# Thirteen leftover jobs of an mLSTM group, spread later over the inversion's steps and the recurrence

## The chip, the cores and the metric

The kernel runs on one core of one Trainium2 chip. The metric is device microseconds of one execution. The kernel before takes 1678.4 us, the median of 3 runs (1678.28 to 1679.74). The execution that was profiled took 1676.48 us; its span, from the first to the last instruction, is 1674.7 us. TensorE's clock has two levels here, 1.2 and 2.4 GHz; the profile gives it as a granted share of full speed, 0.5 or 1.0, and in a stretch with both something between.

## The reference, cut to what matters

Two layers. Each is a half-step SwiGLU FFN, a layer norm, a mixer, a layer norm, a second FFN and a norm. The mixer runs two head groups on one projection `p` and joins them by `w_out`. All is float32, for a prompt of 256 tokens (four chunks of 64) and eight sample sequences of eight tokens.

```
# _rwkv7: a matrix state per head, token by token
sa = einsum('bhvk,bhk->bhv', S, -kk_t)
S  = S * w_t + sa * (kk_t * a_t) + v_t * k_t
y  = einsum('bhvk,bhk->bhv', S, r_t)
# _mlstm: a matrix memory C [128 x 128] per head and sequence, a key sum n, chunk by chunk
h = num / max(|den|, exp(-m_t))
C = dec * C + einsum('bhs,bhsd,bhse->bhde', ws, kc, vc)
n = dec * n + einsum('bhs,bhsd->bhd', ws, kc)
h = normalised over the head; out = sigmoid(o_pre) * h
```

The kernel turns the RWKV recurrence into matrix form: per chunk a triangular matrix is inverted by doubling (the inversion), and then the four prompt chunks are run in order, each needing the state that the last one left (the recurrence).

## The kernel before, in words

Weights come in tiles of 512 KB through four slots `raw`, are split by ScalarE into a high part `whi` (L2100) and by VectorE into a low part `wlo` (L2212), and each product takes three passes on TensorE (L1904 to L1906). This fills most of the span. The change lies in the mixer between the projections `w_in` and `w_out`.

The order of every engine's work is written out by hand, and each engine works strictly in that order. The mixer's part that matters has two stages.

**The inversion.** `tensor_mixers` runs NSTEP = 27 steps, n = 0 to 26. In step n TensorE does `product(n)` (L674), then `grow(n-1)` (L686 and L690; from step 24 on L690 alone), then one `side` job (L636, L640 or L649), and then what tables put at that step. VectorE masks the product (`t1`, L1560), ScalarE copies the growth (L1066); four or five chunks take turns, so a step's result is wanted some steps later.

**The recurrence.** For each chunk c = 0 to 3 TensorE does r (L787), u (L800), s (L816) and y (L719, L825). VectorE adds r to a stored part (`rsb`, L1476), which u needs; VectorE and ScalarE each copy half of u (L1478, L1077), which s needs; VectorE makes the new state of s (L1485 or L1487) and its decayed form (`sdec`, L1491), and r of the next chunk needs the state. Between u and s, and between r and u, stand jobs of the samples: `side` 27 and L730 (128 matmuls of 16 columns) at the turn from c = 0 to c = 1, L739 in c = 1, L748 and L758 in c = 2, L768 and L772 in c = 3. Behind `sdec` VectorE does other work before the next `rsb`: `head_scaled` in c = 0 (L1412 to L1416), one `head_spread` in c = 1 and one in c = 2 (L1458 to L1468, six small instructions).

**The leftovers.** Thirteen jobs of the mLSTM group stand in the tuple LEFT. The C jobs 0 to 7 update the samples' memories: job i handles half of the sequences of head i // 2 by one matmul of 64 rows and 512 columns (L585) and four updates on VectorE (L1428). H 0, H 1 and H 2 turn the normalised heads of the three token tiles and multiply them by the output gate (L422 or L423, then L1434). N makes the key sums (L594; L1437, L1440, L1442), T turns them (L423; L1444).

```
LEFT = (("C", 0), ("C", 1), ("C", 2), ("C", 3), ("H", 0), ("H", 1), ("C", 4), ("C", 5), ("C", 6), ("C", 7),
        ("N", 0), ("T", 0), ("H", 2))
```

`left_over` is TensorE's part and `left_over_done` VectorE's. Job u writes bank 4 + u % 3, so it waits for job u - 3 on VectorE. A C job also needs the masked values that GpSimd makes (L1718); GpSimd waits for jobs 2, 4 and 10 of `left_mm` for its own next pieces (L1718 twice, L1730 once). C0, the samples' memories, lies in the four `raw` slots. SyncE stores each head as soon as its two C jobs are done (L1888), waits until all four are out, and only then starts the loads of `w_out` (L1846) into those slots. ScalarE splits the first three of them in c = 2 (L2100). It first waits for all thirteen leftovers and makes the high part of the mLSTM half (L1090), and VectorE then makes the low part (L1507), ahead of c = 3's `rsb`.

Of the kernel before, what the change touches and what calls it, by code (L numbers as in the profile page):

```python
# [44 lines left out]
def hymba_kernel(nc, I, O):  # L45
# [52 lines left out]
    with ExitStack() as ctx:  # L98
# [247 lines left out]
        NSTEP = sum(NLV)  # L346
# [78 lines left out]
        def heads4(b, at=0):  # L425
            return b[:, at * NJ * CH:(at + 1) * NJ * CH].rearrange("p (j v) -> p j v", j=NJ)
# [145 lines left out]
        NLEFT = len(LEFT)  # L572
# [189 lines left out]
        def samples_memory_after(pe, L, j):  # L762

            if j == 0:
                pe.wait_ge(left_done.sem, left_done.by(L, NLEFT))
            pe.wait_ge(memory_terms.sem, memory_terms.by(L, j + 1))
            for q, part in enumerate(PART):
                pe.matmul(bank[4 + j][part, :], uv[:, NPC, j, q, :], bktm[j][q], start=True, stop=False,  # L768
                          skip_group_check=True)
            for b in range(SB):  # L770
                for q, part in enumerate(PART):
                    last = pe.matmul(bank[4 + j][part, b * NA:(b + 1) * NA], s0[part, b, j, :],  # L772
                                     decay[part, b, j, :], start=False, stop=(b == SB - 1), skip_group_check=True)
            last.then_inc(ss_mm.sem, 1)

        def recurrence(pe, L):

            for c in range(NPC):
                if c == 0:
                    pe.wait_ge(x_copied.sem, x_copied.by(L, NSTEP))  # L780
                    pe.wait_ge(side_copied.sem, side_copied.by(L, ENDS))
                    rhs = yr[:, slot(0), :, :]
                else:
                    pe.wait_ge(s_ready.sem, s_ready.by(L, c))
                    for j in range(NJ):
                        for part in PART:
                            last = pe.matmul(bank[0][part, j * NA:(j + 1) * NA], ar[part, j, c, 0, :],  # L787
                                             state[part, c % 2, j, :], start=True, stop=True)
                    last.then_inc(r_mm.sem, 1)
                    if c == 1:  # L790
                        samples_memory_products(pe, L)
                    if c == 2:
                        samples_u(pe, L)
                    if c == 3:
                        samples_memory_after(pe, L, 0)
                    pe.wait_ge(r_ready.sem, r_ready.by(L, c))
                    rhs = rsb[:, :, :]
                for j in range(NJ):
                    for part in PART:
                        last = pe.matmul(bank[1][part, j * NA:(j + 1) * NA], xti[part, c, j, :], rhs[part, j, :],  # L800
                                         start=True, stop=True)
                last.then_inc(u_mm.sem, 1)
                if c == 0:
                    side(pe, L, NSIDE - 1)
                    left_over(pe, L, NLEFT - 2)
                if c == 1:
                    samples_r(pe, L)
                    left_over(pe, L, NLEFT - 1)
                if c == 2:
                    samples_y(pe, L)  # L810
                if c == 3:
                    samples_memory_after(pe, L, 1)
                pe.wait_ge(u_ready.sem, u_ready.by(L, 2 * c + 2))
                for j in range(NJ):
                    for q, part in enumerate(PART):
                        last = pe.matmul(bank[0][part, (NJ + j) * NA:(NJ + j + 1) * NA], bkt[c][:, j, q, :],  # L816
                                         uv[:, c, j, q, :], start=True, stop=True)
                last.then_inc(s_mm.sem, 1)
                if c:
                    pe.wait_ge(y_ready.sem, y_ready.by(L, c))  # L820
                last = own_part_of_y(pe, bank[2], c)
                if c:
                    for j in range(NJ):
                        for part in PART:
                            last = pe.matmul(bank[2][part, j * NA:(j + 1) * NA], ar[part, j, c, 1, :],  # L825
                                             state[part, c % 2, j, :], start=False, stop=True, skip_group_check=True)
                last.then_inc(y_mm.sem, 1)

            samples_memory_after(pe, L, 2)
            samples_memory_after(pe, L, 3)  # L830
            pe.wait_ge(y_ready.sem, y_ready.by(L, NPC))
            for half, chunks_ in enumerate(((NPC, 0, 1, 2), (3,))):
                pe.wait_ge(yn_ready.sem, yn_ready.by(L, half + 1))
                for j in range(NJ):
                    for c in chunks_:
                        for part in PART:
                            last = pe.matmul(bank[j][part, c * CH:(c + 1) * CH], yr[part, slot(c), j, :],
                                             ident[part, part], start=True, stop=True)
            last.then_inc(y_back.sem, 1)

            pe.wait_ge(sw_ready.sem, sw_ready.by(L, 1))
            for j in range(NJ):
                for part in PART:
                    last = pe.matmul(bank[4][part, j * NA:(j + 1) * NA], state[part, NPC % 2, j, :],
                                     ident[part, part], start=True, stop=True)
            last.then_inc(ss_mm.sem, 1)

        def tensor_mixers(pe, L):
# [15 lines left out]
            for n in range(NSTEP):  # L864
# [13 lines left out]
                for u in range(NLEFT):  # L878
                    if LEFT_AT[u] == n:
                        left_over(pe, L, u)  # L880
# [3 lines left out]
        NUM_AT = (7, 12)  # L884
        SCORES_AT = (9, 14)
        HEAD_AT = (17, 18, 19, 20)
        LEFT_AT = (21, 21, 22, 22, 23, 23, 24, 24, 25, 25, 26, NSTEP, NSTEP)


        def rwkv_tile_previous(act, L, t):  # L890
# [579 lines left out]
        def vector_recurrence(dve, L, split_lo):  # L1470
            tt, stt = dve.tensor_tensor, dve.scalar_tensor_tensor

            for c in range(NPC):
                if c:
                    dve.wait_ge(r_mm.sem, r_mm.by(L, c))
                    tt(rsb[:, :, :], heads4(bank[0]), yr[:, slot(c), :, :], ALU.add).then_inc(r_ready.sem, 1)  # L1476
                dve.wait_ge(u_mm.sem, u_mm.by(L, c + 1))
                dve.tensor_copy(uv[PART[0], c, :, 0, :], heads4(bank[1])[PART[0]]).then_inc(u_ready.sem, 1)  # L1478
                if c == 2:
                    dve.wait_ge(samples_mm.sem, samples_mm.by(L, 3))  # L1480
                    dve.tensor_copy(uv[PART[0], NPC, :, 0, :], heads4(bank[3])[PART[0]]).then_inc(us_ready.sem, 1)
                dve.wait_ge(s_mm.sem, s_mm.by(L, c + 1))
                if c == 0:
                    dve.wait_ge(ends_left.sem, ends_left.by(L, 32))
                    last = dve.tensor_copy(state[:, 1, :, :], heads4(bank[0], 1))  # L1485
                else:
                    last = tt(state[:, (c + 1) % 2, :, :], sdec[:, :, :], heads4(bank[0], 1), ALU.add)  # L1487
                last.then_inc(s_ready.sem, 1)
                if c + 1 < NPC:
                    dve.drain()  # L1490
                    tt(sdec[:, :, :], state[:, (c + 1) % 2, :, :],  # L1491
                       bcast(dlast[:, :, c + 1:c + 2], 2, NA), ALU.mult)
                    dve.drain()
                if c == 0:
                    left_over_done(dve, L, NLEFT - 2)
                    head_scaled(dve, L, 1)
                if c == 1:
                    left_over_done(dve, L, NLEFT - 1)
                    dve.wait_ge(y_ready.sem, y_ready.by(L, 1))
                    head_spread(dve, slot(0))  # L1500
                    dve.wait_ge(samples_mm.sem, samples_mm.by(L, 2))
                    tt(rsb_s[:, :, :], heads4(bank[3]), yr[:, slot(NPC), :, :], ALU.add).then_inc(rs_ready.sem, 1)
                if c == 2:
                    dve.wait_ge(y_ready.sem, y_ready.by(L, 2))
                    head_spread(dve, slot(1))
                    dve.wait_ge(yb_hi.sem, yb_hi.by(L, 1))
                    tt(xl[:, NJ:KT, :], og[:, :, :], xh[:, NJ:KT, :].bitcast(F32), ALU.subtract).then_inc(  # L1507
                        yb_split.sem, 1)
# [29 lines left out]
        def vector_mixers(dve, L, split_lo):  # L1538
# [16 lines left out]
            for n in range(NCH, NSTEP):  # L1555
# [19 lines left out]
                for u in range(NLEFT):  # L1575
                    if LEFT_AT[u] == n:
                        left_over_done(dve, L, u)
            vector_recurrence(dve, L, split_lo)

        LOGS_AT = (5, 10, 15)  # L1580
# [832 lines left out]
```

## Time and profile before

| | us |
|---|---|
| median of 3 runs | 1678.4 |
| the profiled execution | 1676.48 |
| its span | 1674.7 |
| TensorE matmul busy | 1562.3 (93%) |
| VectorE busy | 866.8 (52%) |
| ScalarE busy | 659.8 (39%) |
| GpSimd busy | 406.0 (24%) |
| chain that ended last: TensorE, VectorE, ScalarE | 83%, 7%, 4% |

The chain of waits follows the work that ended last back to the start: a piece of it is time that an engine spent while everything after it was waiting. A piece's time is what it adds to the end, so matmuls that overlap appear there with less than their own length. A row of the timeline has the start, the length of the group, the engine, the line, what it writes and reads, and in brackets how long the engine stood idle before it and who released it. PE is TensorE, DVE VectorE, ACT ScalarE, POOL GpSimd, SPq SyncE's DMA queue. Each bass matmul in float32 shows as two matmul records.

### The profile page before, as it was taken

Reading aid. Unit: us, or ns where it says so; the run is one execution under the profiler, and the core shown is the slowest. Engines: PE = TensorE matmul, PEld = TensorE weight load, DVE = VectorE, ACT = ScalarE, POOL = GpSimd, SP = SyncE. Lnnn points to the kernel's source line nnn. Section 1 sums busy time; section 2 is a strip of 40 time slices with the busy share of each in tenths; the row PEclk is TensorE's granted clock in tenths of the full one; section 3 lists DMA queues with packets and bytes.
Section 4 is the critical chain, followed back from the end, with each engine's and each line's share of the span. In section 5 each row is a group of like instructions: output and inputs, shape, how many; then the busy total and the mean of one; then the engine's idle time right before and its main releaser. Section 6 shows DMA issues by size and latency. Waiting matters only on the chain.

```text
span 1674.7 us, 34803 instructions
## 1 busy us (share of the span) xinstructions
PE 1562.3 (93%) x13868; PEld 1497.5 (89%) x13868; DVE 866.8 (52%) x1347; ACT 659.8 (39%) x1067; POOL 406.0 (24%) x427
## 2 busy tenths in 40 slices
PE   7999999989997799999899999999999977999994
PEld 7999998988976699999799999889878776999993
DVE  4444336675455564444464444467734566544434
ACT  4333335746332443333343333366353235333332
POOL 6222542013130332221052231011032213222111
PEclk9999999989997899999999999999899898999997
DMA  7554552432131445544355554344410432555430
GB/s 200 150 150 150 153 150 79 124 101 54 28 100 52 129 130 148 149 150 151 101 145 150 149 162 153 89 114 114 112 31 3 111 105 83 169 150 150 151 101 32
DMA packets 307200, 197.75 MB, mean 118 GB/s; under 512 B 7516, under 2 KB 282320, under 8 KB 307096
## 3 DMA queue, kind: packets, MB, share of 16 engines
q1 hardware_dynamic: 303512, 189.64, 39.1%
q0 software_dynamic: 3584, 6.62, 1.6%
q8 instruction: 77, 1.26, 0.3%
q14 instruction: 27, 0.22, 0.0%
HBM read 187.46 MB, written 8.78 MB: 117 GB/s over the span
## 4 chain that ended last, share of the span: by engine, by line
PE 83%; DVE 7%; ACT 4%; issue 2%; POOL 1%; DVEq 1%; POOLq 1%; ACTq 0%; DMA 0%
PE bank L1904 23%; PE bank L1905 22%; PE bank L1906 22%; DVE wlo L2212 1%; PE bank L674 1%; POOLq L2357 1%; PE bank L690 1%; PE bank L585 1%; PE bank L423 1%; PE bank L686 1%; PE bank L1975 1%; PE bank L561 1%; POOL xl L2336 1%; PE bank L1977 1%; PE bank L1968 1%
## 5 line engine op out<-in xcount | busy, mean ns | idle before, releaser
L1904 PE MATMUL bank<-xh,whi 128*128 128x320 f32 x2016 | 634.6, 315 | 30.5 <-POOL xl L2366 25.6
L2212 DVE TENSOR_TENSOR wlo<-raw,whi 128x1024 fp32r<-128x1024 f32 x340 | 428.9, 1264 | 421.7 <-ACT whi L2100 421.1
L1905 PE MATMUL bank<-xl,whi 128*128 128x320 f32 x2016 | 630.1, 313 | 0.0
L1906 PE MATMUL bank<-xh,wlo 128*128 128x320 f32 x2016 | 629.7, 312 | 0.0
L2100 ACT ACTIVATE whi<-raw 128x1024 fp32r<-128x1024 f32 x340 | 359.3, 1059 | 566.3 <-PE bank L1906 562.5
L1904 PEld LDWEIGHTS bank<-xh,whi 128*128 128x128 f32 x2016 | 385.1, 191 | 37.5 <-issue 34.3
L1905 PEld LDWEIGHTS bank<-xl,whi 128*128 128x128 f32 x2016 | 385.3, 191 | 0.5
L1906 PEld LDWEIGHTS bank<-xh,wlo 128*128 128x128 f32 x2016 | 384.9, 191 | 0.0
L2346 POOL TENSOR_TENSOR hl<-scratch,hh 128x320 f32 x88 | 146.1, 1661 | 436.0 <-DVE scratch L2265 436.0
L1904 PE MATMUL bank<-hh,whi 128*128 (+1 forms) x704 | 218.4, 310 | 0.7 <-ACT vec L2136 0.7
L1906 PE MATMUL bank<-hh,wlo 128*128 (+1 forms) x704 | 217.2, 309 | 0.0
L1905 PE MATMUL bank<-hl,whi 128*128 (+1 forms) x704 | 217.2, 309 | 0.0
L1904 PEld LDWEIGHTS bank<-hh,whi 128*128 128x128 f32 x704 | 132.3, 188 | 1.3 <-ACT vec L2136 1.0
L1905 PEld LDWEIGHTS bank<-hl,whi 128*128 128x128 f32 x704 | 132.3, 188 | 0.3
L1906 PEld LDWEIGHTS bank<-hh,wlo 128*128 128x128 f32 x704 | 132.3, 188 | 0.0
L2264 DVE TENSOR_TENSOR hh<-scratch,bank 128x320 f32 (+1 forms) x88 | 42.9, 487 | 121.4 <-PE bank L1906 118.8
L2366 POOL TENSOR_TENSOR xl<-x,xh 128x320 fp32r<-128x320 f32 x48 | 46.8, 975 | 203.9 <-DVE x L2245 203.9
L391 POOL TENSOR_TENSOR gbias<-ones 1x1 f32<-1x1 f32 x10 | 13.6, 1363 | 210.2 <-DVE scratch L1203 133.5
L1066 ACT ACTIVATE z<-bank 128x512 f32<-128x512 f32 (+1 forms) x54 | 27.9, 516 | 93.0 <-PE bank L690 92.3
L2105 ACT ACTIVATE scratch<-z 128x320 f32<-128x320 f32 x48 | 20.8, 471 | 70.7 <-DVE z L2219 70.7
L2118 ACT ACTIVATE xh<-z,vec 128x320 fp32r<-128x320 f32 x48 | 31.4, 654 | 43.6 <-DVE z L2241 43.6
L2265 DVE TENSOR_TENSOR scratch<-scratch,bank 128x320 f32<-128x320 f32 x88 | 42.2, 480 | 0.0
(362 smaller groups left out, 1569.3 us busy)
## 6 DMA issues: line engine op xcount, KB each, us to landing
raw<-in_ffn_wg SPq DMA_DIRECT2D x88, 512.0 KB, 3.8
raw<-in_ffn_wu SPq DMA_DIRECT2D x88, 512.0 KB, 3.8
raw<-in_ffn_wd SPq DMA_DIRECT2D x88, 512.0 KB, 3.6
raw<-in_w_in SPq DMA_DIRECT2D x60, 512.0 KB, 3.8
raw<-in_w_out SPq DMA_DIRECT2D x16, 512.0 KB, 5.3
raw<-in_state_C SPq DMA_DIRECT2D x8, 512.0 KB, 6.1
out_s_C<-raw SPq DMA_DIRECT2D x8, 512.0 KB, 3.5
ring<-in_state_wkv POOLq DMA_DIRECT2D x2, 1024.0 KB, 8.5
```

Of the source, the lines that this page charges most:

```text
L1066: act.activation(xx[:, c, lo:hi, :, :].rearrange("p x j s -> p (x j s)"), bank[2 + n % 2][:, lo * NJ * CH:hi * NJ * CH], ACT.Copy).then_in ...
L1904: pe.matmul(out, w_hi, hi, start=start, stop=False)
L1905: pe.matmul(out, w_hi, lo, start=False, stop=False)
L1906: return pe.matmul(out, w_lo, hi, start=False, stop=stop)
L2100: act.activation(whi[:, slot, :], raw[:, slot, :], ACT.Copy).then_inc(hi_ready.sem, 1)
L2105: act.activation(sq[:, o, :], z[:, o, :], ACT.Square).then_inc(sq_ready.sem, 1)
L2118: act.activation(xh[:, o, :], z[:, o, :], ACT.Identity, scale=g, bias=b).then_inc(xh_ready.sem, 1)
L2212: dve.tensor_tensor(wlo[:, slot, :], raw[:, slot, :], whi[:, slot, :].bitcast(F32), ALU.subtract).then_inc(lo_ready.sem, 1)
L2264: dve.tensor_tensor(out, silu[:, s, :], bank[d % RS][:, 0:T], ALU.mult)
L2265: dve.tensor_tensor(hval[:, s, :], silu[:, s, :], bank[d % RS][:, 0:T], ALU.mult).then_inc(up_done.sem, 1)
L2346: pool.tensor_tensor(at(hl), hval[:, k % 2, :], at(hh).bitcast(F32), ALU.subtract).then_inc(hl_done.sem, 1)
L2366: pool.tensor_tensor(xl[:, o, :], x[:, o, :], xh[:, o, :].bitcast(F32), ALU.subtract).then_inc(x_ready.sem, 1)
```

## The change

The table LEFT_AT, which gives each leftover its step, is stretched. Entries of NSTEP + c mean chunk c of the recurrence, and the two loops there, on TensorE and on VectorE, now read the table; before, one job stood at c = 0 and one at c = 1. The order of the thirteen is the same.

| | before | after |
|---|---|---|
| step 21 | C 0, C 1 | C 0 |
| step 22 | C 2, C 3 | C 1 |
| step 23 | H 0, H 1 | C 2 |
| step 24 | C 4, C 5 | C 3 |
| step 25 | C 6, C 7 | H 0 |
| step 26 | N | H 1 |
| c = 0 | T | C 4, C 5 |
| c = 1 | H 2 | C 6, C 7, N |
| c = 2 | | T, H 2 |

```diff
@@ TensorE, recurrence(), between u and s of chunk c
                 if c == 0:
                     side(pe, L, NSIDE - 1)
-                    left_over(pe, L, NLEFT - 2)
                 if c == 1:
                     samples_r(pe, L)
-                    left_over(pe, L, NLEFT - 1)
                 if c == 2:
                     samples_y(pe, L)
                 if c == 3:
                     samples_memory_after(pe, L, 1)
+                for u in range(NLEFT):
+                    if LEFT_AT[u] == NSTEP + c:
+                        left_over(pe, L, u)
                 pe.wait_ge(u_ready.sem, u_ready.by(L, 2 * c + 2))
@@ the table
-        LEFT_AT = (21, 21, 22, 22, 23, 23, 24, 24, 25, 25, 26, NSTEP, NSTEP)
+        LEFT_AT = (21, 22, 23, 24, 25, 26, NSTEP, NSTEP, NSTEP + 1, NSTEP + 1, NSTEP + 1, NSTEP + 2, NSTEP + 2)
@@ VectorE, vector_recurrence(), behind sdec of chunk c
+                for u in range(NLEFT):
+                    if LEFT_AT[u] == NSTEP + c:
+                        left_over_done(dve, L, u)
                 if c == 0:
-                    left_over_done(dve, L, NLEFT - 2)
                     head_scaled(dve, L, 1)
                 if c == 1:
-                    left_over_done(dve, L, NLEFT - 1)
                     dve.wait_ge(y_ready.sem, y_ready.by(L, 1))
```

TensorE in chunk 1 of the recurrence, from L730's end to s (L800 is u, L739 a samples' job, L423 the job H 2, L816 s); before:

```order
L800 MATMUL bank<-scratch,z 64x64 [waits r_ready]
L800 MATMUL bank<-scratch,z 64x64 x7
L739 MATMUL bank<-ident,scratch 64x64 [waits s0sum_ready]
L739 MATMUL bank<-ident,scratch 64x64 x7
L423 MATMUL bank<-ident,ring 128x64 [waits h_ready,left_done]
L423 MATMUL bank<-ident,ring 128x64 x3
L816 MATMUL bank<-scratch 64x64 [waits u_ready]
L816 MATMUL bank<-scratch 64x64 x7
```

The same place after; L585 is a C job, L594 the job N, and s is now L817:

```order
L800 MATMUL bank<-scratch,z 64x64 [waits r_ready]
L800 MATMUL bank<-scratch,z 64x64 x7
L739 MATMUL bank<-ident,scratch 64x64 [waits s0sum_ready]
L739 MATMUL bank<-ident,scratch 64x64 x7
L585 MATMUL bank<-scratch,ring 128x512 [waits vmask_ready,left_done] x2
L594 MATMUL bank<-bmask,ring 128x8 [waits left_done]
L594 MATMUL bank<-bmask,ring 128x8 x3
L817 MATMUL bank<-scratch 64x64 [waits u_ready]
L817 MATMUL bank<-scratch 64x64 x7
```

C 6, C 7 and N stand ahead of chunk 1's s in place of H 2.

VectorE in chunk 1, from the new state (L1487) to the next `rsb` (L1476); L1434 is the job H 2, L1458 to L1468 `head_spread`; before:

```order
L1487 TENSOR_TENSOR scratch<-scratch,bank 128x256 [waits s_mm]
L1491 TENSOR_TENSOR scratch<-scratch 128x256
L1434 TENSOR_TENSOR scratch<-bank,scratch 128x4x64 [waits left_mm]
L1458 TENSOR_REDUCE scratch<-scratch 128x4 [waits y_ready]
L1460 TENSOR_SCALAR scratch<-scratch 128x4
```

The same place after (the lines of VectorE's loop are one or two further down); L1429 are the updates of a C job, L1438 to L1443 the job N:

```order
L1488 TENSOR_TENSOR scratch<-scratch,bank 128x256 [waits s_mm]
L1492 TENSOR_TENSOR scratch<-scratch 128x256
L1429 SCALAR_TENSOR_TENSOR raw<-raw,ring,bank 128x128 [waits left_mm]
L1429 SCALAR_TENSOR_TENSOR raw<-raw,ring,bank 128x128 x3
L1429 SCALAR_TENSOR_TENSOR raw<-raw,ring,bank 128x128 [waits left_mm]
L1429 SCALAR_TENSOR_TENSOR raw<-raw,ring,bank 128x128 x3
L1438 COPY scratch<-scratch 128x4 [waits left_mm]
L1441 TENSOR_TENSOR scratch<-scratch,ring 128x32
L1443 TENSOR_TENSOR scratch<-scratch,bank 128x32
L1459 TENSOR_REDUCE scratch<-scratch 128x4 [waits y_ready]
L1461 TENSOR_SCALAR scratch<-scratch 128x4
```

Eleven instructions stand between `sdec` and `head_spread` where one stood.

## Rows read from the trace of the kernel before

**Rows 1.** The page: span, and busy time by engine

```profile
PE 1562.3 (93%) x13868; PEld 1497.5 (89%) x13868; DVE 866.8 (52%) x1347; ACT 659.8 (39%) x1067; POOL 406.0 (24%) x427
```

**Rows 2.** Stretches: length; busy PE, PEld, DVE, ACT, POOL; PEclk; DMA share; GB/s

```profile
481.34:493.34 12.00, 11.52 (x225) 8.67 (x224) 10.19 (x36) 3.42 (x8) 0.00 (x0) 1.00 0.60 168
493.34:520.76 27.42, 23.68 (x494) 21.42 (x495) 13.19 (x32) 7.10 (x14) 9.56 (x8) 0.75 0.37 97
...
1312.97:1341.69 28.72, 23.68 (x495) 21.29 (x495) 13.08 (x32) 7.54 (x14) 9.57 (x8) 0.76 0.35 93
```

**Rows 3.** Chain of waits, layer 0, inversion: start, us, engine, tile, line

```profile
487.34 1.91 PE bank L585 x4
...
491.26 0.98 PE bank L594 x8
```

**Rows 4.** Chain of waits, layer 0, recurrence, c=0 to c=3

```profile
494.96 0.21 PE bank L423
...
495.82 0.44 DVE scratch L1485
...
496.98 3.83 PE bank L730 x128
500.81 0.93 PE bank L800 x16
...
502.62 1.89 PE bank L423 x8
504.51 1.07 PE bank L816 x16
...
506.62 0.42 DVE scratch L1434
...
509.36 0.34 DVE scratch L1502
...
510.42 0.61 PE bank L800 x16
```

**Rows 5.** Timeline, layer 0, VectorE and GpSimd

```profile
481.01 1.29 DVE L1434 TENSOR_TENSOR scratch<-bank,scratch 128x512 f32<-128x512 f32 x2 [0.90 <-PE bank L422]
...
489.18 2.14 DVE L1428 SCALAR_TENSOR_TENSOR raw<-raw,ring,bank 128x128 f32<-128x128 f32 x8
...
492.65 0.19 DVE L1442 TENSOR_TENSOR scratch<-scratch,bank 128x32 f32<-128x32 f32 x1
...
495.22 1.90 POOL L1730 TENSOR_TENSOR z<-scratch,bmask 128x1024 f32<-128x1024 f32 x1
...
496.33 1.07 DVE L1491 TENSOR_TENSOR scratch<-scratch 128x256 f32<-128x256 f32 x1
...
497.48 0.28 DVE L1444 COPY scratch<-bank 36x128 f32<-36x128 f32 x1
...
498.76 0.41 DVE L1476 TENSOR_TENSOR scratch<-bank,scratch 128x256 f32<-128x256 f32 x1
...
506.12 0.43 DVE L1491 TENSOR_TENSOR scratch<-scratch 128x256 f32<-128x256 f32 x1
...
518.88 1.49 DVE L1507 TENSOR_TENSOR xl<-scratch,xh 128x1280 fp32r<-128x1280 f32 x1 [0.33 <-ACT xh L1090]
```

**Rows 6.** Stretches of layer 0 for TensorE's clock; columns as in rows 2

```profile
500.70:504.40 3.70, 3.70 (x43) 3.50 (x41) 0.42 (x1) 0.98 (x2) 3.12 (x5) 0.50 0.81 209
...
507.30:510.70 3.40, 1.53 (x51) 1.39 (x48) 2.34 (x8) 0.38 (x1) 0.00 (x0) 0.99 0.00 2
510.70:516.60 5.90, 5.06 (x86) 4.52 (x84) 2.02 (x5) 0.65 (x2) 0.00 (x0) 0.50 0.01 3
```

**Rows 7.** Timeline, layer 0: loads of w_out, and their first use

```profile
494.86 3.76 SPq L1846 DMA_DIRECT2D raw<-in_w_out  x4
...
518.74 2.95 ACT L2100 ACTIVATE whi<-raw 128x1024 fp32r<-128x1024 f32 x3
```

**Rows 8.** The page, DMA issues: KB each, us to landing

```profile
raw<-in_w_out SPq DMA_DIRECT2D x16, 512.0 KB, 5.3
```

## The prediction

> **What bounds the kernel now.** The page of busy times comes first: TensorE works 93% of the span and no other engine over 52% [rows 1], so what counts is what lies on TensorE's path. Then the stretches of the mixer [rows 2]. In layer 0's steps 24 to 26, the first row, TensorE is busy 11.52 of 12.00 us at full clock and VectorE 10.19. In layer 0's recurrence, from u of c = 0 up to u of c = 3, the second row, TensorE is busy 23.68 of 27.42 us at a clock of 0.75, VectorE 13.19. So the inversion is bound by TensorE, and the recurrence is neither full nor fast. Who sets its pace the chain of waits tells [rows 4]: it passes from TensorE to VectorE and back in every chunk. After s of c = 1 it stays on VectorE, from the state through H 2's update (L1434) and `head_spread` to L1502, and only then goes back to TensorE. The question for each moved job is whether it falls into a wait of its engine. On TensorE the jobs stand between u and s. There the wait is only for the copies of u, and a samples' job fills it already. TensorE's true wait, at 507.3 to 510.7, where 1.53 of 3.40 us are busy [rows 6], stands behind r of c = 2, and no job is put there.
>
> **The inversion gives back.** C 4 to C 7 leave it: a pair is 1.91 us of the chain, twice 3.82 [rows 3]. N leaves: 0.98 [rows 3]. H 0 and H 1 stay, only later. Together 4.80. Can VectorE follow the shorter steps? Steps 24 to 26 shrink by 2.8 us to some 9.2. VectorE's load there goes from 10.19 [rows 2] down by two pairs of updates (4.28) and N (TensorE's part ends at 492.24 and VectorE's at 492.84, so some 0.55), and up by C 3 (half of 2.14) and H 0, H 1 (1.29) [rows 3, 5]: 7.7 us. It fits. Placing them in order, the last mask comes some 0.15 us late, behind `head_means`, C 3, `head_spread` and H 0; an estimate. Gain 4.65 us.
>
> **c = 0.** C 4 and C 5 stand ahead of s, behind `side` 27 that already covers the copies of u: +1.91, as in the inversion [rows 3]. T leaves: -0.21 [rows 4], some 0.25 with its second half. +1.65.
> On VectorE two pairs of four updates are queued behind `sdec`, and behind them `head_scaled` and `rsb`, for which u of c = 1 waits. TensorE has L730 beside it. Before, `rsb` starts at 498.76 [rows 5], 2.94 after the state copy's start at 495.82; u starts 4.99 after it, at L730's end [rows 4]. The updates add 2.14, T's copy leaves (0.28), so `rsb` starts at +4.80 and ends at +5.2: 0.2 to 0.3 too late. But `sdec` took 1.07 us here and 0.43 in c = 1 [rows 5]; in c = 0 GpSimd's L1730 ran beside it, until 497.12. Now s is 1.65 later against GpSimd's start, so `sdec` comes behind it and takes 0.43. `rsb` then ends at +4.6, and L730 hides all. I take 0, with 0.3 as the other end. The GPSIMD Engine Reference of the Trainium skill (Specifications) says that GpSimd shares its SBUF interfaces with VectorE and collides with instructions with two SBUF inputs; by that the updates, which read one of their tensors from PSUM, are not slowed.
>
> **c = 1, TensorE.** C 6, C 7 and N stand ahead of s, H 2 leaves. The clock decides the size. From 500.7 to 504.4 it is 0.50 [rows 6], and H 2 took 1.89 [rows 4] where N, eight matmuls on weights of the same shape, took 0.98 at full clock. At full clock: +1.91 + 0.98 - 1.89 = +1.0. At half clock no row shows a C pair. Its columns stream without a gap, so I double it: 3.8, and N 1.89: +3.8. I take the pair at half clock and the clock back at full for N and s: 3.8 + 0.98 - 1.89 = +2.9, less some 0.4 that s (1.07) gains: +2.5.
>
> **c = 1, VectorE.** This is the side that the chain passes through. Between `sdec` and `head_spread` stood H 2's update, 0.42 [rows 4]. Now 2.14 + 0.55 [rows 5]: +2.3, and TensorE waits all of it. Queued behind are L1502 and `rsb`, on which u of c = 2 hangs.
>
> **c = 2.** TensorE waits 2.3 us longer before it, so the clock should be at 0.50 not only from 510.7 [rows 6] but for u too: 0.93 in c = 1 against 0.61 [rows 4]: +0.3. T and H 2 stand ahead of s: H 2 at half clock 1.89, T 0.3: +2.2 (at full clock 1.2). VectorE gets T and H 2, 0.28 + 0.42, ahead of `head_spread` and L1507; before L1507 it waited 0.33 us for ScalarE [rows 5], which is not delayed with it, so between 0.37 and 0.7: +0.5.
>
> **Hidden.** The loads of `w_out` start after the last store of C0, so after C 7's update. Before, 3.5 us lay between the updates' end (491.3) and the first load (494.86), and ScalarE needed the first tile at 518.74 [rows 5, 7]. C 7's update now ends near 508.5, the loads start near 512, and the splits come near 523.5. They were issued within 3.76 us, and a tile takes 5.3 us to land [rows 7, 8]: the last is in by 521. GpSimd's last L1730 waits for C 7's matmuls and is wanted after c = 3. Both cost nothing while c = 2 lasts.
>
> **The sum per layer:** -4.65 + 1.65 + 0 + 2.5 + 2.3 + 2.5 + 0.5 = +4.8 us. Layer 1 has the same order, and its recurrence takes 28.72 us at 0.76 [rows 2], so twice: +9.6. On the profiled 1676.5 that is 1686.1; the median lies 1.9 above the profiled execution, so the forecast is 1688.0.
>
> **The rivals.**
> *A. The clock.* The recurrence runs at 0.75 on average [rows 2], half of its time at 0.50. The C jobs stream 512 columns each, where L730 streams 16. If they lift the clock, old work gets faster too. At full clock throughout, c = 1 costs +1.0 on the new work and saves 1.3 on u, L739 and s; c = 2 costs T 0.2 and H 2 0.98 and saves 1.6. Sum: -4.65 + 1.65 + 1.0 - 1.3 + 2.3 + 1.2 - 1.6 + 0.5 = -0.9 a layer, 1676.6 in all. For it speaks that L730's thin matmuls are what ran before the clock fell. Against it: the longer wait before c = 2, and that u, L739 and H 2 kept TensorE busy all of 500.7 to 504.4 and the clock stayed down. TensorE: Matmul & The Clock Gate of the Trainium skill (What's actually happening) has activity release the throttle, which speaks for A and against this forecast; the busy 3.70 us at 0.50 show that busy alone did not.
> *B. The moved work is hidden in the recurrence.* TensorE stands 3.7 us of 27.42 and VectorE 14.2 [rows 2]. Were the waits where the jobs are put, the 4.65 would stay: 1678.4 - 9.3 = 1669.1. Against it the order: jobs are placed ahead of s.
> *C. All at half clock and the waits add up:* c = 1 +3.8, c = 0 +0.3, `sdec` or L1507 late by 0.5: +6.9 a layer, 1692.
> *D. Between A and the forecast:* the clock returns early in c = 1 or c = 2 only, 1.5 to 2 us less a layer, 1684.
>
> **Chances.** Forecast 0.58 (1685 to 1691), D 0.18, C 0.08, A 0.11, B 0.05. No change within 0.2%, 3.4 us, which is about what a measurement can tell apart, is A and a slice of D. So faster 0.05, same 0.12, slower 0.83. The range takes the forecast, D and C's lower part: 1681 to 1692.5.
>
> **What would show it.** The distance from the last L690 of the inversion to its step 24 falls from 12.0 by 2.8. The pair L585 in c = 1 takes 3.8 in the chain, 1.9 if A holds. The chain in c = 1 goes through eight updates of VectorE before `head_spread`, and TensorE's wait before L748 grows by 2.3. `sdec` of c = 0 takes 0.43. u of c = 1 starts at L730's end. The forecast is wrong if the granted clock of the recurrence rises well over 0.8, or if the recurrence's stretch grows by less than 5 us a layer.

## The result: 0.42% slower

The changed kernel takes 1686.8 us, median of 5 runs (1682.1 to 1688.1), against 1678.8 us (1678.3 to 1680.3, 5 runs). The ratio is 1.0042, 95% interval 1.0027 to 1.0057. Measured once more with the experiments it was 1.0046 (1.0030 to 1.0062). The forecast was 1688.0, slower with a chance of 0.83. The profiled execution has a span of 1683.6 us, 8.9 more than before.

The page of the profile after the change: busy time by engine.

```profile
PE 1564.9 (93%) x13868; PEld 1497.0 (89%) x13868; DVE 866.8 (51%) x1347; ACT 660.4 (39%) x1067; POOL 406.3 (24%) x427
```

The same instructions as in [rows 1], the same work on VectorE to 0.1 us; TensorE's busy time is 2.6 us longer. What changed is only where they stand. The stretches of the changed kernel that answer to [rows 2], columns as there (length; busy PE, PEld, DVE, ACT, POOL; PEclk; DMA share; GB/s): layer 0's recurrence from u of c = 0 to u of c = 3, layer 1's, and layer 1's inversion from step 21 to u of c = 0.

```profile
490.52:524.91 34.39, 27.49 (x510) 22.58 (x510) 16.96 (x51) 7.18 (x14) 9.64 (x8) 0.80 0.38 102
1316.62:1351.37 34.75, 27.46 (x511) 22.56 (x511) 16.96 (x51) 7.54 (x14) 9.65 (x8) 0.80 0.36 101
1294.68:1316.62 21.94, 19.98 (x396) 15.01 (x395) 12.82 (x38) 7.30 (x17) 7.79 (x4) 0.92 0.19 55
```

The recurrence grew by 7.0 us in layer 0 and by 6.0 in layer 1. Steps 21 to 26 took 25.9 us before in either layer (from L674 of step 21, at 467.45 and 1287.08, to u at 493.34 and 1312.97) and take 21.9: a gain of 3.95. TensorE is 3.8 us busier in the recurrence and waits for the rest: it stands still for 6.9 us, against 3.7.

The chain of waits in layer 0's recurrence after the change, which answers to [rows 4]: start, us, engine, tile, line. L817 is s, L1488 the new state, L1492 `sdec`, L1429 the updates of a C job.

```profile
490.52 0.68 PE bank L800 x16
...
492.13 1.91 PE bank L585 x4
...
494.70 0.44 DVE scratch L1486
...
495.87 3.72 PE bank L730 x128
...
500.26 0.68 PE bank L739 x16
500.94 1.91 PE bank L585 x4
502.85 0.79 PE bank L594 x8
...
504.30 0.42 DVE scratch L1488
504.82 0.43 DVE scratch L1492
...
506.18 1.29 DVE raw L1429 x5
...
510.25 0.34 DVE scratch L1504
510.63 1.12 PE bank L748 x16
...
515.63 2.47 PE bank L423 x10
...
519.19 0.42 DVE scratch L1488
```

Read it in three parts. In c = 0 and c = 1 the two pairs L585 stand whole in the chain, ahead of s. Behind `sdec` of c = 1 the chain runs through L1429, then N, then `head_spread`, for 6.3 us before TensorE gets L748; before the change it was 4.1. In c = 2 T and H 2 stand in the chain with 2.47 us at half clock. The two stretches below are of the changed kernel: 2 us of that wait, in which TensorE does nothing, and c = 2 behind it, which ran at half clock from end to end.

```profile
506.00:508.00 2.00, 0.00 (x0) 0.00 (x0) 1.93 (x10) 0.00 (x0) 0.00 (x0) 1.00 0.00 0
510.63:519.19 8.56, 7.71 (x96) 6.79 (x98) 1.03 (x3) 0.65 (x2) 0.00 (x0) 0.50 0.92 237
```

**Where the 8.9 us of the profiled pair lie.** The mixers' two stages give -3.95 + 6.98 = +3.0 us in layer 0 and -3.95 + 6.03 = +2.1 in layer 1, 5.1 together. The rest is the place at which TensorE's clock fell in stretches that the change does not touch. The largest: layer 1's inversion ahead of step 21, first the kernel before, then the changed one.

```profile
1245.88:1287.08 41.20, 40.32 (x873) 38.21 (x872) 16.20 (x46) 13.96 (x31) 4.04 (x4) 0.96 0.01 3
```

```profile
1250.39:1294.68 44.29, 43.39 (x874) 41.23 (x873) 16.30 (x46) 14.07 (x31) 4.04 (x4) 0.88 0.01 3
```

The same instructions took 3.1 us more at 0.88 than at 0.96. No term of the forecast has these 3.1 us. A slower mixer is not what brings them: from the first L674 of layer 1 to step 21 it is 54.1 to 54.2 us in five of the twelve traces of this case (the kernel before among them), 56.4 in one and 57.6 to 57.8 in six, and to these six belong the two of the version below that is faster than the kernel before. The remaining 0.7 us are smaller differences elsewhere, each way. So single executions of this kernel scatter by several us, and a moved job is priced from its stretch of the chain, not from a span.

### The profile page after: what moved, and what is told of

Its sections match the earlier page's. It is cut to its first block, busy times and chain, and to the rows that moved or that the text cites. A ratio compares the mean times of both kernels' runs of the same rounds, so it can differ in the third digit from the quotient of the medians.

```text
span 1683.6 us, 34803 instructions
## 1 busy us (share of the span) xinstructions
PE 1564.9 (93%) x13868; PEld 1497.0 (89%) x13868; DVE 866.8 (51%) x1347; ACT 660.4 (39%) x1067; POOL 406.3 (24%) x427
## 4 chain that ended last, share of the span: by engine, by line
PE 81%; DVE 8%; ACT 4%; issue 2%; DVEq 2%; POOL 1%; POOLq 1%; ACTq 0%; DMA 0%
PE bank L1906 22%; PE bank L1907 22%; PE bank L1908 22%; DVE wlo L2214 1%; POOLq L2359 1%; PE bank L674 1%; PE bank L585 1%; PE bank L423 1%; PE bank L690 1%; PE bank L686 1%; PE bank L1977 1%; PE bank L561 1%; PE bank L1979 1%; POOL xl L2338 1%; DVE x L2247 1%
```

## The experiments

All were timed in 5 rounds, each group beside the kernel before on the same chip. The stretches named are: the inversion, step 21 to u of c = 0; **c = 1**, L739 to its new state; **the wait**, that state to L748; **c = 2**, L748 to its new state.

### A ladder in three rungs

It adds the moves one after the other, from the last backwards, by the table alone (on the changed kernel's loops):

```diff
-LEFT_AT = (21, 22, 23, 24, 25, 26, NSTEP, NSTEP, NSTEP + 1, NSTEP + 1, NSTEP + 1, NSTEP + 2, NSTEP + 2)
+LEFT_AT = (21, 21, 22, 22, 23, 23, 24, 24, 25, 25, 26, NSTEP + 2, NSTEP + 2)                       # rung 1
+LEFT_AT = (21, 21, 22, 22, 23, 23, 24, 24, NSTEP + 1, NSTEP + 1, NSTEP + 1, NSTEP + 2, NSTEP + 2)  # rung 2
+LEFT_AT = (21, 21, 22, 22, 23, 23, NSTEP, NSTEP, NSTEP + 1, NSTEP + 1, NSTEP + 1, NSTEP + 2, NSTEP + 2)  # rung 3
```

Rung 1, only T and H 2 go to c = 2:

> Ladder, first rung: of the whole change only T moves from c = 0 to c = 2 and H 2 from c = 1 to c = 2; C 4 to C 7, N, H 0 and H 1 stay in the inversion. By the order (theory 1: jobs ahead of s are paid in full on TensorE, VectorE's part is paid behind sdec): the inversion unchanged; c = 1 loses H 2, 1.89 us on TensorE and 0.42 on VectorE; c = 2 gains T and H 2, 2.2 us at half clock, and up to 0.5 on VectorE. Sum about 0 a layer, 1678 to 1680. Theory 2 (the clock decides): the sum is set by where the clock stands at half speed; if less work ahead of c = 2 shortens TensorE's wait there, c = 2 keeps full clock and the layer gains 1 to 2 us.

Rung 2, and C 6, C 7, N to c = 1:

> Ladder, second rung: as the first, and C 6, C 7 and N move from steps 25 and 26 into c = 1. C 4 and C 5 stay at step 24. Theory 1: the inversion loses 2.9 us; c = 1 gains 1.91 + 0.98 on TensorE at full clock, 3.8 + 1.9 at half, and 2.7 us on VectorE behind sdec (eight updates and N). Net over the first rung +2.7 a layer at full clock, up to +5 at half. What I look for besides the time is the clock in c = 1: no long columns stand in c = 0 here, so if it was C 4 and C 5 that kept the clock up through L730 in the changed kernel, it falls here as it did before the change, and u, L739 and C 6, C 7 run at half; if the clock stays up here too, C 4 and C 5 were not what kept it.

Rung 3, and C 4, C 5 to c = 0:

> Ladder, third rung: as the second, and C 4 and C 5 move from step 24 into c = 0; H 0 and H 1 stay together at step 23 and C 0 to C 3 in pairs at 21 and 22. This has the recurrence of the changed kernel and another inversion. Theory 1: -1.91 in the inversion, +1.91 in c = 0, VectorE's eight updates hidden by L730: 0 over the second rung but for the clock. Against the changed kernel: TensorE's work in the inversion is the same, so equal by TensorE's sum; if VectorE has become the bound of steps 24 to 26 there (it got C 2's, C 3's, H 0's and H 1's part beside head_means and head_spread), this rung's inversion is 0.5 to 1 us a layer shorter.

The changed kernel once more:

> The changed kernel once more, for the scatter and the place of the half-clock stretches. The chain in both mixers should repeat to 0.3 us where the clock stands alike. If the 3.4 us that layer 1 lost ahead of step 21 in the first profile came from the clock's place alone and not from the change, they are absent or elsewhere here, while the recurrence again takes 34 to 35 us a layer. Median within 1682 to 1688.

| | median, us | ratio to before (95%) | inversion, layers 0, 1 | c = 1 | the wait | c = 2 |
|---|---|---|---|---|---|---|
| before | 1679.7 | | 25.9, 25.9 | 4.1, 4.1 | 4.1, 4.1 | 5.4, 5.1 |
| rung 1 | 1679.7 | 1.0000 (0.9989-1.0011) | 25.9, 25.9 | 2.2, 2.3 | 3.8, 3.8 | 8.5, 7.7 |
| rung 2 | 1689.6 | 1.0061 (1.0048-1.0075) | 23.4, 23.4 | 7.4, 7.4 | 6.3, 6.3 | 8.6, 8.5 |
| rung 3 | 1688.8 | 1.0052 (1.0039-1.0066) | 21.3, 21.7 | 7.4, 4.1 | 6.3, 6.3 | 8.6, 8.6 |
| changed, again | 1686.6 | 1.0046 (1.0030-1.0062) | 23.5, 21.9 | 7.4, 4.1 | 6.3, 6.3 | 8.5, 8.6 |

Rung 1 costs nothing and wins nothing, as theory 1 had it; the clock did not stay up in c = 2. The whole loss comes with rung 2. Three jobs gave back 2.5 us in the inversion and cost 5.2 in c = 1 and 2.5 in the wait. They are 2.89 us of TensorE's chain [rows 3]; with nothing left at step 26, TensorE waits for VectorE's mask (L1562) ahead of the last L690, where it had no wait before:

```profile
488.39 0.68 PE L690 MATMUL bank<-z,spare 64*64 64x64 f32 x16 [0.44 <-DVE spare L1562]
```

Rung 3 shifts C 4 and C 5 at no price that the times can tell (1.0052 beside 1.0061). It has the changed kernel's recurrence and the same work in the inversion, but in pairs, and its inversion is 0.7 us shorter than the changed kernel's 21.9 in layer 0 and 0.2 in layer 1.

In rung 2 the pair C 6, C 7, with its 512 columns a matmul, ran at half clock, which neither of the first two traces shows. Its chain of waits in c = 1 of layer 0, and below it a stretch of the same execution, columns as in [rows 2]:

```profile
498.46 0.87 PE bank L739 x16
499.34 3.71 PE bank L585 x4
503.05 1.51 PE bank L594 x8
504.55 1.07 PE bank L817 x16
```

```profile
495.50:505.50 10.00, 10.00 (x105) 7.78 (x103) 0.42 (x1) 0.98 (x2) 3.21 (x2) 0.50 0.00 0
```

A pair takes 3.71 us at half clock and 1.91 at full, N 1.51 and 0.79. TensorE was busy for all of 10.00 us, 3.71 of them with the pair L585, and the granted clock stayed at 0.50. In this stretch neither being busy nor the long columns brought it back.

In the repeat of the changed kernel layer 0's c = 1 was at half clock, and layer 1's at full. Layer 0's chain there, against 500.26 to 504.30 above:

```profile
499.44 1.12 PE bank L739 x16
500.56 3.71 PE bank L585 x4
504.27 1.51 PE bank L594 x8
505.78 1.07 PE bank L817 x16
506.88 0.42 DVE scratch L1488
```

The order is the same and c = 1 takes 7.4 us where the first profile had 4.05. The recurrence of layer 0 took 37.8 us here, not the 34 to 35 that were expected, which had left this out. Its inversion took 23.5 us at a granted clock of 0.85, against 21.9 at 0.92; the difference lies ahead of step 24, behind which both take 9.5. Ahead of step 21 in layer 1 the clock stood low here too, as in the first profile and not in the kernel before. An earlier delay alone does not bring that about: rung 2 enters layer 1's first L674 at 1238.29 and takes 54.2 us to step 21, this execution enters it at 1238.35 and takes 57.6. What decides it stays open.

### VectorE's updates, and its statistics

VectorE does its part of the jobs at c behind the copy of u, while it waits for s:

```diff
@@ vector_recurrence()
+                for u in range(NLEFT):
+                    if LEFT_AT[u] == NSTEP + c:
+                        left_over_done(dve, L, u)
                 dve.wait_ge(s_mm.sem, s_mm.by(L, c + 1))
 ...
-                for u in range(NLEFT):
-                    if LEFT_AT[u] == NSTEP + c:
-                        left_over_done(dve, L, u)
```

> The changed kernel, but VectorE does its part of the jobs at c right behind the copy of u, where it waits for s, and not behind sdec. TensorE's order is that of the changed kernel. Theory 1 (VectorE's updates behind sdec are on the chain in c = 1 only): from the state of c = 1 to L748 falls from 6.33 us to about 4.0 (before the change 4.13 with H 2's update there), c = 0 rises by some 0.5 because C 5's updates end after s, so -2 us a layer, 1682 to 1683. Theory 2 (they hide, and the loss is TensorE's and the clock's): no change, 1686 to 1687.

1684.3 us beside 1678.4 (ratio 1.0033, 1.0019 to 1.0048; single runs 1675 to 1690). In its trace the wait is 3.8 us in both layers, where it was 6.3. Layer 0's chain:

```profile
507.89 0.42 DVE scratch L1491
...
508.41 0.42 DVE scratch L1495
...
508.90 0.42 DVE scratch L1459
...
511.69 0.68 PE bank L748 x16
```

L1459, `head_spread`, follows `sdec` at once. c = 0 grew by 0.6 as expected. Behind the shorter wait c = 2 ran at full clock and took 5.3 us, T and H 2 included, although c = 1 was at half clock with 7.3. The length of the wait alone does not decide this, as rung 1 had 3.8 us of wait too and c = 2 at 0.51 and 0.62. Theory 1 holds by the stretch. The median won only some 2 us, half of the 4 expected, and the intervals overlap. The profiled execution was the fastest of the twelve, 1675.2 us and 9 below their median, so its full clock in c = 2 need not be what the others had.

VectorE's statistics of the samples' heads two steps earlier:

```diff
-        MEANS_AT = (17, 24)
+        MEANS_AT = (17, 22)
-        SPREADS_AT = (18, 25)
+        SPREADS_AT = (18, 23)
```

> The changed kernel with VectorE's head_means of the samples at step 22 in place of 24 and their head_spread at 23 in place of 25. Nothing of TensorE's order changes. If VectorE has become the bound of steps 24 to 26, where the chain of the changed kernel runs through it for 8 us, the distance from step 24 to u of c = 0 falls from 9.56 us towards the 9.2 of TensorE's own sum, and at most by 0.5; if it is TensorE's, it stays at 9.56. In time 0.5 to 1 us at most, below what the rounds can tell; the stretch decides.

1686.2 us beside 1678.4 (ratio 1.0052, 1.0036 to 1.0067), no gain. From step 24 to u of c = 0 it is 9.43 us, against 9.55. The chain of the changed kernel runs through VectorE for 8 us there, but TensorE's own work ends only 0.12 us sooner, as this kernel shows, whose chain is TensorE's alone there.

```profile
480.62 1.05 PE bank L585 x2
...
483.68 0.59 PE bank L422 x4
...
486.28 0.59 PE bank L422 x4
```

A lone C job takes 1.05 us of the chain and a lone H 0.59. Before, a pair of C took 1.91 [rows 3] and the pair H 0, H 1, in the chain of the kernel before:

```profile
480.53 0.87 PE bank L422 x8
```

Torn apart, the two H cost 1.18 us in place of 0.87, and C 3 1.05 in place of half of 1.91.

### Jobs in TensorE's wait, and a version that beats both

T and H 2 of the changed kernel behind r of c = 2:

```diff
@@ recurrence()
                     if c == 2:
+                        left_over(pe, L, NLEFT - 2)
+                        left_over(pe, L, NLEFT - 1)
                         samples_u(pe, L)
 ...
-                    if LEFT_AT[u] == NSTEP + c:
+                    if LEFT_AT[u] == NSTEP + c and c < 2:
                         left_over(pe, L, u)
```

> The changed kernel, but TensorE does T and H 2 behind r of c = 2, ahead of L748, where it waits 4.8 us for VectorE, and not ahead of s. VectorE's order is the changed kernel's. If a job costs its full length ahead of s and nothing in the wait, the stretch from L748 to the state of c = 2 falls from 8.56 us to 5.1 to 6.1 (before the change 5.4), with the stretch ahead of L748 unchanged at 6.33: -2.5 to -3.1 a layer, 1680 to 1682. If T and H 2 only move the loss, the sum of both stretches stays at 14.9.

1682.1 us beside 1678.6 (ratio 1.0017, 1.0002 to 1.0032). In both layers c = 2 fell from 8.6 to 6.1 us, and the wait stayed at 6.3. Its timeline shows the two jobs inside the wait (L423), and its chain no longer has them:

```profile
513.60 0.38 PE L423 MATMUL bank<-ident,scratch 128*36 128x128 f32 x2 [1.19 <-DVE scratch L1445]
513.90 1.10 PE L423 MATMUL bank<-ident,ring 64*128 64x64 f32 x8
```

```profile
516.14 1.12 PE bank L748 x16
...
520.08 1.05 PE bank L758 x16
521.13 1.07 PE bank L819 x16
```

The place ahead of s, not the job, was what c = 2 paid for. This profiled execution was the slowest of its twelve, 1689.6 us, with c = 1 at half clock in both layers.

From this a version against the kernel before: the C jobs back in pairs, and the three turned heads in TensorE's wait of c = 2, their part on VectorE where that waits for s.

```diff
+        LEFT = (("C", 0), ("C", 1), ("C", 2), ("C", 3), ("C", 4), ("C", 5), ("C", 6), ("C", 7),
+                ("N", 0), ("T", 0), ("H", 0), ("H", 1), ("H", 2))
+        LEFT_AT = (21, 21, 22, 22, 23, 23, 24, 24, 25, NSTEP, NSTEP + 2, NSTEP + 2, NSTEP + 2)
@@ recurrence(), ahead of samples_u; those at c < 2 stay between u and s
+                        for u in range(NLEFT):
+                            if LEFT_AT[u] == NSTEP + c:
+                                left_over(pe, L, u)
@@ vector_recurrence(), c == 2, behind the copies of u; those at c < 2 stay behind sdec
+                    for u in range(NLEFT):
+                        if LEFT_AT[u] == NSTEP + c:
+                            left_over_done(dve, L, u)
```

> A version against the kernel before, made from the reading that a job costs its full length ahead of s, and nothing in TensorE's wait behind r of c = 2. C 0 to C 7 in pairs at steps 21 to 24, N at step 25, T in c = 0, and H 0, H 1 and H 2 on TensorE behind r of c = 2, ahead of L748, where it stood idle for 1.9 us; their updates on VectorE behind the copies of u in c = 2, where it waited 3.3 us for s. Against before: the inversion loses H 0 and H 1 (0.87), c = 1 loses H 2 on TensorE (1.9 at half clock) and on VectorE (0.35), c = 2 gains nothing if the three fit the wait. -3 us a layer, 1673 to 1674 beside a before of 1679.7. If jobs cost their length wherever they stand, it comes out equal to before.

> The version with the three turned heads in TensorE's wait, once more, on another chip perhaps: 0.995 to 0.997 of the kernel before, as the first time 0.9958. It settles whether the gain is the order's or the clock's: the stretch from u of c = 0 to u of c = 3 between 23 and 26 us in both layers, against 27.4 and 28.7 before.

1672.3 us beside 1678.4 (ratio 0.9958, 0.9945 to 0.9971), and again 1670.7 beside 1678.6 (0.9953, 0.9939 to 0.9966): 6 to 8 us faster than the kernel before. Its timeline around the wait of c = 2, layer 0:

```profile
505.23 0.63 PE L787 MATMUL bank<-scratch 64*64 64x64 f32 x16
...
505.80 1.09 PE L422 MATMUL bank<-ident,ring 128*128 128x128 f32 x8
...
506.82 1.10 PE L423 MATMUL bank<-ident,ring 64*128 64x64 f32 x8
...
508.12 0.68 PE L748 MATMUL bank<-scratch,z 64*64 64x64 f32 x16 [0.20 <-DVE scratch L1510]
...
509.99 1.60 DVE L1438 TENSOR_TENSOR scratch<-bank,scratch 128x512 f32<-128x512 f32 x3
...
512.08 0.42 DVE L1494 TENSOR_TENSOR scratch<-scratch,bank 128x256 f32<-128x256 f32 x1 [0.49 <-PE bank L820]
```

TensorE waits 0.20 us before L748, where it waited 1.9, and VectorE 0.49 us for s with the three updates done. Layer 0's recurrence fell from 27.4 to 23.4 us (23.4 again in the second trace), layer 1's from 28.7 to 25.8 (26.0). More than the 3 us a layer that the moved work is worth came of it in layer 0, since the clock stood higher there, 0.93 against 0.75:

```profile
493.88:517.29 23.41, 20.66 (x502) 18.54 (x502) 14.29 (x34) 7.50 (x14) 9.59 (x8) 0.93 0.40 104
```

Behind the filled wait c = 2 took 3.96 us at full clock in both layers and in both traces. The inversion won only 0.3 to 0.6 us of the 0.87, since TensorE waits 0.54 us (layer 0) and 0.23 us (layer 1) ahead of the last L690, as in rung 2.

### What keeps the clock up into c = 1

On the changed kernel's loops, C 6, C 7 and N stand in c = 0, T and H 2 in c = 1, and all else as before the change:

```diff
+LEFT_AT = (21, 21, 22, 22, 23, 23, 24, 24, NSTEP, NSTEP, NSTEP, NSTEP + 1, NSTEP + 1)
```

> One C pair in c = 0 and a light c = 1: the table of before, but C 6, C 7 and N in c = 0 ahead of s, T and H 2 in c = 1 ahead of s. It asks what keeps the clock up through L730 and u of c = 1. Theory 1 (the 512-column matmuls ahead of L730 do): L739 to the state of c = 1 runs at full clock in most passes, near 2.6 us, where the rungs without a C pair in c = 0 had half clock there in all their passes. Theory 2 (the place of the clock's falls is chance): half clock in both layers as there, near 4.5 us. For the time: the inversion loses 2.5 to 2.9, c = 0 gains 2.9 less T, rsb comes up to 0.4 late, c = 1 gains T: 0 to +1 a layer at half clock, -1 to -2 at full clock; 1676 to 1681.

1680.6 us beside 1678.6 (ratio 1.0009, 0.9999 to 1.0019). c = 1 ran at half clock in both layers, 4.63 us, so theory 1 failed its test. Over all traces, c = 1 was at full clock in 6 of 14 passes with a C pair in c = 0 and in none of 10 without one. A pair seems to shift the fall at times; what decides it stays open. For c = 2 the twelve traces say more: behind the waits of 6.3 us it ran at 0.50 or 0.51 in all twelve passes, behind those of 3.8 to 4.5 us at 1.00 in six of twelve.

## Why the prediction was right, point by point

The sum was +4.8 us a layer; the stretches give +3.0 and +2.1 with c = 1 at full clock, and 3.4 more in each pass at half. The recurrence alone was to grow by 9.45 a layer and grew by 7.0 and 6.0, and steps 24 to 26 were to shrink by 2.8 and shrank by 2.5 (12.01 to 9.55). The terms:

- **The inversion gives back 4.65: over-sized by 0.7.** It is 3.95. The step that VectorE can follow held nearly: it costs 0.12 us, not 0.15. Missing was that lone jobs cost more of TensorE's chain than half a pair: by the prices above 0.19 for each of two torn pairs of C and 0.31 for the two H, 0.7 together. Where the clock stood low ahead of step 24, as in the repeat's layer 0, only 2.4 came back.
- **c = 0, +1.65, `rsb` hidden: right.** From u to L730's start 5.18 us against 3.47 is +1.7. `sdec` took 0.42 us behind GpSimd's work, not 1.07 [rows 5]. The eight updates took 2.16, against 2.14, but GpSimd stood still beside them here (its L1732 ends at 494.30, they start at 495.72). At step 24 (484.63) they ran beside GpSimd's L1720 and took 0.34 to 0.35 us each, as everywhere else in the trace. The GPSIMD Engine Reference of the Trainium skill (Specifications) says that instructions with two SBUF inputs are those that collide with GpSimd. The traces agree: `sdec`, which has two, took 1.07 beside L1730, and the updates were not slowed.
- **c = 1 on TensorE, +2.5: the step that failed.** I took the pair at half clock and the rest at full. There is no such middle: it was 4.05 against 4.08 us at full clock throughout, nothing lost, and 7.4 at half, +3.3. The bounds (+1.0 with 1.3 gained, +3.8) held both; the value between them was neither. The price of a pair at half clock, doubled to 3.8, was right (3.71); N was put at 1.89 and took 1.51.
- **c = 1 on VectorE, +2.3: right**, +2.2. With the updates moved away the wait fell by 2.5.
- **c = 2, +2.5: under-sized.** It was 8.56 against 5.39 in layer 0, +3.2, and +3.4 in layer 1: L748 too ran at half clock, 1.12 for 0.68, and the whole stretch with it. VectorE's +0.5 was +0.1 in layer 0 and +0.5 in layer 1.
- **Loads hidden: right.** ScalarE's splits started at 522.80, at once behind L1091, and the loads had been issued by 514.9.

Rival A, the clock, came true in half of its place: full clock in c = 1 in three of four passes of the changed kernel's two profiles. It failed in c = 2, in all four. TensorE: Matmul & The Clock Gate of the Trainium skill (What's actually happening) has activity release the throttle; rung 2 with 10.00 us fully busy at 0.50 does not agree, and the measurement decides. Rival B is refuted by rung 2, and rung 1 agrees: T and H 2 ahead of c = 2's s cost what their leaving saved before, 1.0000 in all. D, an early return of the clock, describes the profiled execution better than the forecast's own account of c = 1. That the median came within 1.2 us of 1688.0 is in part luck. Errors cancel: 0.7 us a layer more than I forecast in the inversion and again in c = 2, against 2.5 less in a c = 1 at full clock. In the profiled pair the mixers' two stages give only 5.1 of the 9.6 us forecast, and 3.1 of its 8.9 us are the clock's place ahead of step 21, which no term had. In the repeat, with one c = 1 at half clock, they give 10.0.

## What to carry to other kernels

An idle share tells nothing of where to put a job: the recurrence's engines stood idle for microseconds, and every job put ahead of the instruction that the next stage waits for was paid in full. Look for the place in the order where the engine waits for another, and put the job behind the last instruction before that wait, on each of the two engines by its own wait. A wait that grows can also cost on its far side: here c = 2 ran at half clock behind every wait of 6.3 us. Behind the filled wait it ran at full clock in all four passes; that fits a double gain, but no run separates the two.

## What had not been expected of the hardware

- TensorE's granted clock stayed at 0.50 for 10.00 us in which it was busy without a gap, 3.7 of them in matmuls of 512 columns.
- With the same instructions, layer 1 takes 54.2 or 57.6 us from its first L674 to step 21, at a granted clock of 0.97 or 0.91.
- The same order ran c = 1 in 4.05 or in 7.4 us by the clock alone, in one program, from layer to layer.
- A pair of 512-column matmuls takes 1.91 us of the chain, a lone one 1.05; four transposes 0.59, eight 0.87.
